# The first group of a hybrid decoder layer: another order of projections, copies and weight requests

### Which function is being tuned?

```python
h = rms_norm(x, norm_mix)
q_a, k_a, v_a, q_r, f_r, i_r, g_r = split(h @ w_in)
q_a, k_a = partial_rotary(q_a, pos), partial_rotary(k_a, pos)   # 16 of 64 dims of a head
att = sliding_window_sink_attention(q_a, k_a, v_a, sinks)       # window 128
rec = hgrn2_chunkwise(q_r, f_r, i_r, lb)
x = x + concat(norm(att), norm(rec) * silu(g_r)) @ w_out
# then cross attention, SwiGLU and a final norm
```

### What was edited?

Group 0 gets an order and banks of its own: k, qr, v, q0 to q3, with banks 0, 1, 2, 7, 4, 2, 3, and banks 5 and 6 for the two swaps. The swap of k follows qr, the swap of qr follows v. On ScalarE the copies of k and qr come ahead of the two sines, the copy of v behind them. GpSimd requests its first weight when chunk 3 of x has landed, not chunk 5, and requests them in the new order. Other groups stay as they are; the turn of the three banks isn't advanced by group 0 any more, and starts the first half at bank 0 as before.

```diff
+QKV0 = ["k", "qr", "v", "q0", "q1", "q2", "q3"]
+BANK0 = {"k": 0, "qr": 1, "v": 2, "q0": 7, "q1": 4, "q2": 2, "q3": 3}
+SWAP0 = {"k": 5, "qr": 6}
...
-    lst = [(x, 0) for x in QKV[0:6]]
+    lst = [(x, 0) for x in QKV0[0:6]]
...
     def dense(self, key):
 
+        if key[0] in QKV and key[1] == 0:
+            self.bank[key] = BANK0[key[0]]
+            return self.bank[key]
+        if key[0] == "swap" and key[2] == 0:
+            self.bank[key] = SWAP0[key[1]]
+            return self.bank[key]
         self.bank[key] = self.turn
...
     sums("n1", 0, 4)
-    for x in QKV:
+    for x in QKV0:
         qkv(x, 0)
+        if x == "qr":
+            swap("k", 0)
         if x == "v":
-            swap("k", 0)
-        if x == "q0":
             swap("qr", 0)
...
     norm_root("n1", 0)
-    sin_tables(0)
-    for x in QKV:
+    for x in QKV0:
         if x == "v":
+            sin_tables(0)
             va_copy(0)
         else:
             qc_copy(x, 0)
...
-    pool.wait_ge(*T["in_x05"].at(0))
-    for x in QKV:
+    pool.wait_ge(*T["in_x03"].at(0))
+    for x in QKV0:
         load((x, 0))
```

### What did one profiled run look like?

How to read it: one execution, slowest core, us unless ns; L and a number is a source line. 1 busy time by engine, 2 the same in 40 slices (tenths; PEclk the granted TensorE clock), 3 DMA queues, 4 the chain that set the end, 5 groups by cost and what they waited for, 6 DMA issues and landing times.

```text
span 993.1 us, 17269 instructions; the slowest of 8 cores (985.5 to 993.1 us)
## 1 busy us (share of the span) xinstructions
PE 940.0 (95%) x5270; PEld 456.9 (46%) x5270; DVE 480.4 (48%) x872; ACT 426.8 (43%) x767; POOL 153.3 (15%) x311
## 2 busy tenths in 40 slices
PE   3888999999999889999999999999999999999996
PEld 1444575455455334344444444444444444444444
DVE  4168678597666764356464121343221343211377
ACT  3488877877778556455553111000111000111343
POOL 4113343223313241000011000000000000000000
PEclk9889999999999999999999999999999999999998
DMA  7995398553461773200127232221222221000026
GB/s 154 174 212 136 60 139 233 104 86 109 102 107 34 137 137 58 43 1 1 21 38 128 49 44 43 32 36 29 43 43 32 42 38 29 1 1 1 1 110 230
DMA packets 41558, 74.88 MB, mean 75 GB/s; under 512 B 3968, under 2 KB 9856, under 8 KB 41344
## 3 DMA queue, kind: packets, MB, share of 16 engines
q0 software_dynamic: 25488, 45.82, 30.1%
q1 hardware_dynamic: 15984, 27.96, 8.7%
HBM read 109.48 MB, written 9.44 MB: 120 GB/s over the span
## 4 chain that ended last, share of the span: by engine, by line
PE 86%; DVE 5%; issue 3%; ACT 2%; DMA 1%; SPq 0%; DVEq 0%; ACTq 0%; POOL 0%; POOLq 0%
PE PS L923 30%; PE PS L502 15%; PE PS L448 12%; PE PS L806 6%; PE PS L592 5%; PE PS L893 4%; PE PS L461 3%; PE PS L424 2%; DVE H L1310 1%; PE PS L696 1%; DVE X L1707 1%; DMA X<-xT 1%; PE PS L714 1%; PE PS L535 1%; PE PS L722 1%
## 5 line engine op out<-in xcount | busy, mean ns | idle before, releaser
L923 PE MATMUL PS<-HTF,W 128*128 128x512 bf16 x1408 | 305.0, 379 | 0.7 <-DVE HTF L1310 0.7
L923 PEld LDWEIGHTS PS<-HTF,W 128*128 128x128 bf16 x1408 | 137.7, 98 | 167.3 <-issue 1.6
L1275 ACT ACTIVATE GS<-PS 128x512 f32<-128x512 f32 x88 | 52.5, 597 | 345.6 <-PE PS L923 345.6
L1728 POOL DMA_DIRECT2D W<-wu x174 | 93.0, 553 | 573.4 <-PE PS L923 188.2
L1680 DVE TENSOR_TENSOR HID<-PS,GS 128x512 bf16<-128x512 f32 x88 | 60.9, 692 | 232.8 <-PE PS L923 232.3
L448 PE MATMUL PS<-H,W 128*128 128x512 bf16 x576 | 141.3, 391 | 9.8 <-DVE H L1310 6.6
L1397 DVE TENSOR_TENSOR X<-PS,X 128x512 f32<-128x512 f32 x96 | 66.3, 691 | 95.4 <-PE PS L502 59.2
L502 PE MATMUL PS<-HID,W 128*128 128x512 bf16 x480 | 103.9, 379 | 0.0
L448 PEld LDWEIGHTS PS<-H,W 128*128 128x128 bf16 x576 | 54.5, 100 | 75.7 <-issue 23.6
L502 PEld LDWEIGHTS PS<-HID,W 128*128 128x128 bf16 x480 | 47.0, 98 | 56.6
L806 PE MATMUL PS<-H,W 128*128 128x512 bf16 x256 | 60.1, 386 | 2.6 <-DVE H L1310 2.6
(11 more groups left out here) (137 smaller groups left out, 1017.9 us busy)
## 6 DMA issues: line engine op xcount, KB each, us to landing
W<-wu POOLq DMA_DIRECT2D x158, 256.0 KB, 5.1
X<-xT SPq DMA_DIRECT2D x12, 1024.0 KB, 13.3
yT<-X SPq DMA_DIRECT2D x6, 1024.0 KB, 4.3
W<-wu POOLq DMA_DIRECT2D x16, 224.0 KB, 3.4
X<-xT SPq DMA_DIRECT2D x8, 256.0 KB, 8.4
yT<-X SPq DMA_DIRECT2D x8, 256.0 KB, 2.4
T<-pos SPq DMA_DIRECT2D x4, 256.0 KB, 6.8
MEMX<-memT SPq DMA_DIRECT2D x1, 1024.0 KB, 33.2
```

The lines of the kernel that those rows point to most:

```text
L923: mm = pe.matmul(M.PS[pb][:, :], lhsT=w[:, c * 128:(c + 1) * 128], rhs=M.HTF[g][:, c, :], start=c == 0, stop=c == 7)
L1728: pool.dma_start(out=dst, in_=M.wu[unit_of(key), :, 0:n]).then_inc(*T["w%d" % s].tick())
```

### How fast was the old version?

| what | number |
|---|---|
| time, median of 3 runs | 994.01 us |
| the profiled execution's own time | 994.1 us |
| its span | 993.1 us (cores 985.5 to 993.1) |
| TensorE busy | 940.0 us, 95% of the span |
| VectorE, ScalarE, GpSimd busy | 480.4, 426.8, 153.3 us |
| chain that ended last | TensorE 86%, VectorE 5% |

### Faster or slower?

Change in run time: -0.38%.

| what | before | after |
|---|---|---|
| time, median | 993.83 us (6 runs) | 990.38 us (6 runs) |
| ratio of the times | | 0.9962, 95% interval 0.9946 to 0.9979 |
| profiled execution, its own time | 994.1 us | 990.11 us |
| spans of the 8 cores | 985.5 to 993.1 us | 983.0 to 988.9 us |
| TensorE busy, share of the span | 940.0 us, 95% | 938.4 us, 95% |

The ratio is 3.8 us less, between 2.1 and 5.4 us. The median of the runs after has two in it that were disturbed; the ratio leaves them out.

The account below looks back on a forecast made before the run. TensorE was taken as held by ScalarE's order of work: 3.05 us idle plus 2.70 us of clock gave 5.75 us, less 0.7 us, about 5.0 us handed on to the end; forecast 989.0 us, range 986.5 to 992.5.

Parts of the forecast that it names:

- idle 3.05 us: TensorE's wait ahead of the key swap for the bf16 key copy on ScalarE; claimed to go entirely, 3.05 us.
- 5.05 us (5.75 less 0.7): Gain forecast up to the attention scores: 5.75 us from idle time and 16 faster matmuls, less 0.7 us taken off.
- the clock's: 16 matmuls of rope queries and first queries after the gap, at 219 ns each, not 388: 2.70 us less.
- the 0.7 us taken off for a slow start and row transfers: Before the scores: 0.7 us deducted for rope queries starting slowly and row transfers that the scores wait for.
- the gain would be handed on: From the scores to the kernel's end: about 5.0 us kept, as later stages are a chain of TensorE work.
- The doubt about the DMA: Half 1's data may land hardly sooner, DMA share being 1.02 at 62 to 80 us; part of gain becomes waits.
- The way to no gain: Sooner weight requests delay last x chunks 1 to 2 us, half 1 waits: 993.5 us; within 0.2% had chance 0.10.

### Why was the prediction right?

The prediction was 989.0 us, 5.0 us less, in a range of 986.5 to 992.5 us; measured were 990.38 us and a ratio worth 3.8 us (2.1 to 5.4).

**The main cause.** Ahead of the first attention scores TensorE waited 3.05 us for the bf16 copy of the keys, which ScalarE made only behind two sines and their table load, and in or right behind that wait the granted clock fell on seven of eight cores. (3.05 us is the slowest core's; on the others it was 2.0 to 3.4 us.) Making the copy at 24 us while TensorE has projections with free banks to work on removes both. Putting only the sines back in front of the copies gives 994.29 us, 1.0002 of before: the whole gain is gone. Conversely, moving the key copy alone, with the old order and banks, gives 0.9988 (1.2 us), because TensorE then waits 1.9 to 3.4 us for a bank that the rope still reads. The copy, the order and the banks are one measure. Order and banks were not split from each other.

**The clock is a share of its own.** The prediction counted 2.70 us for 16 matmuls that would run at 219 ns where they ran at 388. With the idle time left in place and only filled with matmuls that nobody reads, those 16 take 3.61 us and the kernel 991.37 us, ratio 0.9975: 2.5 us (1.4 to 3.6) from the clock alone. The profile's granted clock between 26 and 36 us is 1.00 on all cores there, and 0.66 on the slowest core before. By the Trainium skill, "TensorE: Matmul & The Clock Gate", section "Wait — 56ns, not 53.3ns?", matmuls of 512 columns start 426.7 ns apart at 1.2 GHz and 215.7 ns apart at 2.4 GHz; this case agrees, with weight loads 0.43 us apart in the slow start and 218 ns a matmul afterwards.

**The terms against the trace.** From the end of the keys (the start of the values before, of the rope queries after) to the scores the slowest core before took 24.75 us and the one after 20.01 us. The parts: idle 3.05 us gone, as counted. The 16 matmuls of rope and first queries: 6.04 us before (to the next item), then 8 x 427 ns + 8 x 216 ns = 5.14 us by the spacing and 5.09 us by the trace, so 0.95 us, not 2.70. The values, 2.59 us before, are issued in 1.79 us: 0.80 us that the prediction had not counted. The two swaps: 0.25 us. Against that stands a wait of 0.28 us for the row transfers, and a start 0.3 us later. That makes 4.4 us at the scores, where 5.05 us (5.75 less 0.7) had been forecast.

**The term that was mis-sized** is the clock's, with the 0.7 us taken off for a slow start and row transfers. The rope queries still ran at half clock on six of eight cores, on two of these only in part: keys come one by one as VectorE makes the normed x, 0.66 us apart, and on the slowest core matmuls run at full clock only from 27.48 us on. Before, the values paid part of that slow start (2.59 us, where at full clock they take 1.95); after, the rope queries pay it. So of 2.70 us some 2.0 were had (0.95 + 0.80 + 0.25), and late start and row transfers cost 0.6 us. For clock, slow start and transfers together the prediction had 2.70 - 0.7 = 2.0 us; 1.4 us came of it. That the sum came out so near is in part luck: without the values and the swaps, 1.05 us that nobody had counted, the shortfall would have been 1.7 us.

**What reached the end.** The prediction said that the gain would be handed on. It was: in six comparisons with the kernel before, the start of the scores and the measured time move together: -4.1 and -3.8 us for the change, -2.1 and -2.5 us with the filled wait, +0.4 and +0.5 us with early weights alone, -5.1 and -5.1 us for the change with late weights, -0.3 and +0.2 us with the sines in front, -2.0 and -1.2 us with the early key copy alone. That the last one lost a part on the way isn't shown: its interval is 0.3 to 2.1 us, and its first memory projection starts 2.3 us sooner.

**The doubt about the DMA** was that half 1 would wait for data that land no sooner. The wait came: on seven of eight cores ScalarE waits 0.23 to 2.73 us for the x of group 1 (before, on one core, 0.23 us), and between 62 and 80 us TensorE is busy for 15.27 us on the slowest core, where it was for 17.96 us before. It cost nothing that lasts: the median start of the first memory projection was 120.9 us before and 116.4 us after, 4.5 us sooner, no less than at the scores. The way to no gain, early requests that hold up the last chunks of x by 1 to 2 us, isn't seen: the last step of the norm, which needs them all, starts at 16.4 us in both kernels (medians). And the earlier weight requests, which were to help here, bring nothing: alone they give 1.0005, and without them the change gives 0.9949.

### What carries over to other kernels?

When a wait stands at the head of a chain that TensorE sets, look at the engine it waits for: an eviction that the next matmul needs may stand behind work that nobody needs yet, and a bank whose reader comes late may become the next wait once the first is gone. Price a gap on TensorE by the gap and by the matmuls that follow it at half clock, and look for cores where the clock did not fall: they show the price without an experiment. Test each part of a bundled change alone; here one of the parts (earlier requests) had no share in the gain.

### What did the runs show of the hardware?

**The granted clock doesn't show the slow start.** In the window from 20 to 26 us the profile says 1.00, while the weight loads of the rope queries, one per matmul, come 0.43 us apart, twice the spacing at full clock. The trace's first clock record on this core is of full clock from 27.44 us on; what lies before has no record, and the window counts it as 1.00. The timeline of the kernel after, core 3:

```profile
24.11 0.15 PEld L458 LDWEIGHTS PS<-H,W 128*128 128x128 bf16 x1 [0.28 <-issue]
24.54 0.15 PEld L458 LDWEIGHTS PS<-H,W 128*128 128x128 bf16 x1 [0.28 <-issue]
24.96 0.15 PEld L458 LDWEIGHTS PS<-H,W 128*128 128x128 bf16 x1 [0.28 <-issue]
```

For such a stretch the spacing is the better witness. The Trainium skill, "TensorE: Matmul & The Clock Gate", section "Seeing it yourself", says that on trn2 the recorded clock events have been observed to be unreliable; here the first of them, at 27.44 us, agrees with the spacing, and only the stretch ahead of it misleads.

**With earlier weights the first normed chunk comes later.** With early requests (three kernels) it starts at 17.7, 18.0 and 17.8 us (medians of eight cores), with late ones (four kernels, the one before among them) at 17.5, 17.2, 16.9 and 17.0 us, though the norm itself is no later (its last step starts at 16.1 to 16.5 us and at 16.1 to 16.4 us). VectorE has four steps of the angle tables in front, which wait for the positions; those steps start at 15.3 to 15.6 us with early requests and at 14.5 to 15.1 us with late ones. Kernels with the same requests differ by up to 0.6 us among themselves, so how much it comes to isn't settled. The timeline of the kernel after, core 3:

```profile
15.38 0.43 DVE L1364 CAST T<-T 128x512 f32<-128x512 int32 x1 [10.27 <-DMA T<-pos]
...
15.93 0.63 ACT L966 ACTIVATE NR<-NR 128x512 f32<-128x512 f32 x1
...
17.77 5.39 DVE L1320 SCALAR_TENSOR_TENSOR H<-X,PRM,NR 128x512 bf16<-128x512 f32 x8 [0.30 <-issue]
```

The norm is ready at 16.56 us; VectorE begins at 17.77 us, behind its tables. So it is on 17 of the 24 cores with early requests, where the small load of the positions thus sets the start of the projections, but on 8 of the 32 with late ones; on the rest the norm ends last. By the Trainium skill, "DMA: Bandwidth & Descriptors", section "Queues, rings and completion order", each DMA engine takes turns between the queues that have work; the later landing agrees with that, but no run here moved the load of the positions or the tables, so this chain is read from the trace alone.
